# One 64x64 product for both scan directions in the inverse levels of an RWKV mixer, and turns as products with half an identity

## The chip, the cores and the metric

One core of one Trainium2 chip runs the whole step as one program. The metric is the device time of a run in microseconds. Three runs of the kernel before took 1096.77 to 1097.52 us, with a median of 1097.04 us.

## The reference, cut to what matters

Two layers (DEPTH = 2, width 1024) work on 128 context tokens and 256 latent tokens. Each layer has a mixing sublayer (an RWKV-7 scan in both directions, attention and pooling side by side) and a routed mixture of experts. The change lies in the RWKV scan:

```
def _rwkv7_step(S, inp):
    r_t, w_t, k_t, v_t, kk_t, a_t = inp
    sa = jnp.einsum('bshvk,bshk->bshv', S, -kk_t)
    S = S * w_t[..., None, :] + sa[..., None] * (kk_t * a_t)[..., None, :] + v_t[..., None] * k_t[..., None, :]
    y = jnp.einsum('bshvk,bshk->bshv', S, r_t)
    return S, y
```

It runs over the tokens forwards and backwards, for six heads of 64 channels.

## The kernel before, in words

The scan is done in chunks of C = 64 tokens. Inside a chunk the removals (the term `sa`) form a unit triangular system: X is the inverse of the identity minus a strictly triangular 64x64 matrix A, lower triangular in one scan direction and upper triangular in the other. X is built by doubling. At level k (k = 0 to 5) the diagonal blocks of side b = 2^k are known, and the off-diagonal blocks that join two of them are filled in. Level 0 is A itself under a mask; levels 1 to 5 need two products each.

A layer has three steps (s = 0, 1, 2 in `rwkv_step`), each with two chunks per direction. The six heads are three pairs, j = 0, 1, 2. So for each step and each j there are eight 64x64 systems: two heads e, two directions d and two chunks p. Over both layers that makes 2 x 3 x 5 x 3 = 90 turns of a level, called units here. A unit is:

- `first_product(k, j)` on TensorE (PE), L1059: eight 64x64 products of A (`at_m`) with X (`xx`), and behind them two transposes of X, 128x128, L1067. This waits for `x_up`, the previous level's X.
- a copy of both results from PSUM to `ut_m` by ScalarE (ACT), 128x512, recorded at the helper's line L1706. It signals `t_cp`.
- `second_product(k, j)` on PE, L1077: eight 64x64 products of the turned X with the first result.
- on VectorE (DVE) a `copy_predicated` of the second result into X, L2430: 128x256 under the 0/1 mask `lev` of the level, which picks the entries that the level fills. It signals `x_up`.

Every engine works its queue in written order. PE's order in a step is, for each k: first(k,0), second(k-1,2), first(k,1), second(k,0), first(k,2), second(k,1). Other work is put between by hand: transposes of operands for later (`tok`, L1022) at levels 1 and 2, `state_turn` (L1005), the masked products `masked(j)` (L1035 and L1039) at levels 3 to 5, and in the first step of layer 0 pieces of the next layer's modulation (L1221). ACT and DVE carry the copies of those, and ACT also the exponentials for the next step (L1890).

Around the levels: `removals` (PE, L987) computes A and its counterpart for a step, ACT copies A to `at_m` (L1921, signal `at_cp`), DVE makes level 0 (L2400, signal `at_up`). For s = 1 and 2 this is done at the end of the step before, between `values` (L1124). Then two chunks follow one another (`read`, L1152, `solve`, L1169, `outputs`, L1183 and L1196); `solve` uses X as the stationary operand.

GpSimd (POOL) starts X from the identity (L818), scales operands for the steps s > 0 (L772, L776, L780), then the read operand (L789) and issues small DMAs (L824, L829, L835). It too works in written order: for s = 0 the copies of L818, `read_scaled` and the DMA of L824; for s = 1 and 2 the copies, then `scaled`.

A float32 product stands in the trace as two pairs of records, a weight load (PEld) and a matmul each; a transpose stands as one pair. So a unit has 16 + 2 + 16 = 34 matmul records. Of shapes, "64*64 64x64" is a stationary operand of 64 rows and 64 columns and a moving one of 64 rows and 64 columns.

Of the kernel before, what the change touches and what calls it, by code (L numbers as in the profile page):

```python
# [45 lines left out]
C = 64  # L46
# [108 lines left out]
def constants():  # L155
# [34 lines left out]
    level = np.zeros((P, LEVELS, 2, 2, C), f)  # L190
    s2, t2 = np.arange(P)[:, None] % C, np.arange(C)[None, :]
    for k in range(LEVELS):
        b = 1 << k
        same = s2 // (2 * b) == t2 // (2 * b)
        low = same & ((s2 // b) % 2 == 1) & ((t2 // b) % 2 == 0)
        high = same & ((s2 // b) % 2 == 0) & ((t2 // b) % 2 == 1)
        level[:, k, 0, 0], level[:, k, 0, 1], level[:, k, 1, 0], level[:, k, 1, 1] = low, high, high, low
# [13 lines left out]
def build(nc, a, out):  # L211

    y_prompt, y_sample, new_state, new_k, new_v = out
    with ExitStack() as ctx:
# [26 lines left out]
        lev = sb("lev", [P, LEVELS, 4, C], U8)  # L241
# [29 lines left out]
        xx_b = lora_wa[:, :].rearrange("p (j q n) -> p j q n", j=NJ, q=4)  # L271
        lora_g2 = sb("lora_g2", [P, NJ * P])
        pool_w = sb("pool_w", [P, 2, HD])
        route_w = sb("route_w", [P, KT, 20])
        route_b = sb("route_b", [1, 20])
        ctx_k = sb("ctx_k", [P, P])
        ctx_v = sb("ctx_v", [P, P])
# [3 lines left out]
        REGION = 28800  # L281
# [33 lines left out]
        xx_m = view(NJ, 4, C)  # L315
        at_m = view(NJ, 4, C)
        ut_m = view(NJ, 2 * 4, C)
# [11 lines left out]
        s_sum = view(NJ, 2, C)  # L329
        gn_q = v_tok  # L330
# [64 lines left out]
        level = view(LEVELS * 4 * C)  # L395
        rows_end = ring[:, SLOT_OF[PLACE["w13", DEPTH - 1, NE - 1]], 0:2 * D].rearrange("p (k n) -> p k n", k=2)
        state_out = sb("state_out", [P, NJ, P])
# [10 lines left out]
        k_out, v_out, s_out, y_out_s = sem("k_out"), sem("v_out"), sem("s_out"), sem("y_out_s")  # L408
# [22 lines left out]
        kd_up, read_up = sem("kd_up"), sem("read_up")  # L431
# [123 lines left out]
        def fresh_pairs(j, which):  # L555

            return psum[:, 2 * j:2 * j + 2, 2 * which * C:2 * (which + 1) * C].rearrange("p e (d n) -> p d e n", d=2)

# [172 lines left out]
        def _(pool):  # L731
# [51 lines left out]

            def read_scaled(l, s):
# [7 lines left out]
            for l in range(DEPTH):  # L792
# [9 lines left out]
                pool.dma_start(new_v[0, l].rearrange("t h c -> t (h c)"), vp[:, 0, 0:P]).then_inc(v_out, 16)  # L802

                pool.wait_ge(kh_cp, l + 1)
                pool.dma_start(new_k[0, l].rearrange("t h c -> t (h c)"), kh_out).then_inc(k_out, 16)
# [6 lines left out]
                for s in range(3):  # L812
                    for j in range(NJ):
# [4 lines left out]
                        pool.tensor_copy(inverse_of(s)[:, j], half_ident.unsqueeze(1).broadcast_to([P, 4, C])).then_inc(x_init, 1)  # L818
                    if s > 0:
                        scaled(l, s)  # L820
                    if s == 0:
# [37 lines left out]
                for p in range(PASSES):  # L859
# [8 lines left out]
                    if l + 1 < DEPTH and 3 <= p < 3 + SMALL_PARTS:  # L868
                        pool.wait_ge(route_mm, l + 1)
                        pool.wait_ge(si_mm, l + 1)  # L870
                        small_inputs(l + 1, p - 3)
# [11 lines left out]
        def _(pe):  # L883
# [83 lines left out]
            def rwkv_step(l, s):  # L967
# [8 lines left out]
                def removals(of_step, j):  # L976
# [6 lines left out]
                    for which, (lhs, rhs) in enumerate(((1, 2), (2, 1))):  # L983
                        for d in range(2):
                            for e in range(2):
                                for p in range(2):
                                    last = pe.matmul(bank[2 * j + e][rows64(p), (2 * which + d) * C:(2 * which + d + 1) * C],  # L987
# [58 lines left out]
                def first_product(k, j):  # L1046
# [1799 lines left out]
```

## Time and profile before

| what | value |
|---|---|
| runs, median (lowest to highest) | 1097.04 us (1096.77 to 1097.52) |
| span of the profiled execution, first to last instruction | 1098.5 us |
| busy in the span: PE, PEld, DVE, ACT, POOL | 978.4, 592.9, 487.0, 331.6, 125.4 us |
| mean granted TensorE clock | 0.960 of full speed |
| the six level stages together | 131.5 us |

The span is the only time that is shown for the profiled execution itself; it lies 1.5 us above the median of the runs. A busy PE is not a PE at its peak, since matmuls are pipelined and their ends are modelled. What a group costs in a row is therefore read from where the next group starts, and not from its own duration.

### The profile page before, as it was taken

Reading aid. Unit: us, or ns where it says so; the run is one execution under the profiler, and the core shown is the slowest. Engines: PE = TensorE matmul, PEld = TensorE weight load, DVE = VectorE, ACT = ScalarE, POOL = GpSimd, SP = SyncE. Lnnn points to the kernel's source line nnn. Section 1 sums busy time; section 2 is a strip of 40 time slices with the busy share of each in tenths; the row PEclk is TensorE's granted clock in tenths of the full one; section 3 lists DMA queues with packets and bytes.
Section 4 is the critical chain, followed back from the end, with each engine's and each line's share of the span. In section 5 each row is a group of like instructions: output and inputs, shape, how many; then the busy total and the mean of one; then the engine's idle time right before and its main releaser. Section 6 shows DMA issues by size and latency. Waiting matters only on the chain. (4 is left out here: it accounts for less than half of the span.)

```text
span 1098.5 us, 28631 instructions
## 1 busy us (share of the span) xinstructions
PE 978.4 (89%) x12598; PEld 592.9 (54%) x12598; DVE 487.0 (44%) x1282; ACT 331.6 (30%) x766; POOL 125.4 (11%) x164
## 2 busy tenths in 40 slices
PE   4999998999969999998959999899998899999970
PEld 3866666777844753333247566577776465333320
DVE  0103675355564344332154338654556444433217
ACT  1231116545511222111143311465542032221124
POOL 1300000213000001222100000012300000111110
PEclk9999999999999799999989999999998999999995
DMA  9986655301093377999786664100103673799944
GB/s 349 354 233 215 236 186 207 141 4 50 5 286 135 125 259 282 386 375 370 258 294 193 247 225 167 47 3 4 50 4 108 239 260 121 280 376 387 381 169 163
DMA packets 144600, 224.44 MB, mean 204 GB/s; under 512 B 20732, under 2 KB 98793, under 8 KB 143648
## 3 DMA queue, kind: packets, MB, share of 16 engines
q1 hardware_dynamic: 131744, 185.61, 49.4%
q0 software_dynamic: 10592, 29.64, 7.3%
q10 hardware_dynamic: 2128, 7.21, 1.6%
q8 instruction: 106, 1.74, 0.7%
q14 instruction: 30, 0.25, 0.1%
HBM read 216.73 MB, written 21.14 MB: 217 GB/s over the span
## 5 line engine op out<-in xcount | busy, mean ns | idle before, releaser
L1706 ACT ACTIVATE region<-bank 128x512 f32<-128x512 f32 (+3 forms) x322 | 156.7, 512 | 204.5 <-PE bank L1609 73.8
L1583 PE MATMUL bank<-region 128*32 128x512 f32 x1152 | 171.3, 600 | 8.5 <-issue 5.9
L1583 PEld LDWEIGHTS bank<-region 128*32 128x32 f32 x1152 | 48.4, 111 | 111.6 <-issue 111.6
L1308 PE MATMUL bank<-u,ring 128*128 128x384 f32 x320 | 107.3, 489 | 0.0
L1481 PE MATMUL bank<-ring,u 128*128 128x512 f32 x192 | 86.8, 609 | 7.3 <-DVE u L2546 5.9
L1609 PE MATMUL bank<-ring,region 128*32 128x512 f32 x768 | 87.3, 595 | 1.4 <-ACT region L1706 1.4
L1308 PEld LDWEIGHTS bank<-u,ring 128*128 128x128 f32 x320 | 59.5, 190 | 39.8 <-issue 2.3
L1774 ACT ACTIVATE region<-bank 128x384 f32<-128x384 f32 x50 | 23.7, 491 | 170.9 <-PE bank L1308 98.8
L1481 PEld LDWEIGHTS bank<-ring,u 128*128 128x128 f32 x192 | 36.9, 195 | 53.0 <-issue 44.6
L2679 DVE TENSOR_TENSOR region<-region,bank 128x256 f32<-128x256 f32 x24 | 10.1, 421 | 123.9 <-ACT region L2057 95.1
L1315 PE MATMUL bank<-ring,u 128*128 128x384 f32 x192 | 63.8, 487 | 0.0
L2057 ACT ACTIVATE region<-bank 128x256 f32<-128x256 f32 x24 | 9.2, 384 | 163.9 <-PE bank L1583 163.9
L1583 PE MATMUL bank<-ring,region 128*32 128x512 f32 x384 | 56.5, 594 | 0.0
L1221 PE MATMUL bank<-ring,cond 128*32 128x128 f32 x1408 | 46.3, 287 | 10.6 <-DMA region<-y_rows 10.4
L1221 PEld LDWEIGHTS bank<-ring,cond 128*32 128x32 f32 x1408 | 39.7, 115 | 20.6 <-DMA region<-y_rows 11.3
L2685 DVE COPY region<-bank 128x512 f32<-128x512 f32 x24 | 16.6, 692 | 75.3 <-PE bank L1609 75.3
L1315 PEld LDWEIGHTS bank<-ring,u 128*128 128x128 f32 x192 | 35.7, 190 | 24.7 <-issue 1.9
L1609 PEld LDWEIGHTS bank<-ring,region 128*32 128x32 f32 x768 | 23.1, 109 | 46.5 <-issue 46.1
L2430 DVE COPY_PREDICATED region<-lev,bank 128x256 f32<-128x256 uint8 x60 | 26.9, 450 | 41.7 <-PE bank L1077 41.1
L1077 PE MATMUL bank<-region 64*64 64x64 f32 x1440 | 41.8, 230 | 2.8 <-ACT region L1706 2.7
L844 POOL DMA_INDIRECT region<-u_rows,row_in x22 | 22.7, 1033 | 187.9 <-DVE row_in L2667 172.6
L1077 PEld LDWEIGHTS bank<-region 64*64 64x64 f32 x1440 | 29.3, 133 | 18.3 <-issue 12.1
(328 smaller groups left out, 1555.2 us busy)
## 6 DMA issues: line engine op xcount, KB each, us to landing
ring<-in_w_mod SPq DMA_DIRECT2D x48, 1024.0 KB, 8.5
region<-in_moe_w SPq DMA_DIRECT2D x48, 1024.0 KB, 10.7
ring<-in_moe_w SPq DMA_DIRECT2D x48, 1024.0 KB, 11.9
ring<-in_w_in SPq DMA_DIRECT2D x20, 768.0 KB, 7.3
region<-g_rows POOLq DMA_DIRECT2D x4, 1024.0 KB, 5.3
region<-y_rows SPq DMA_DIRECT2D x4, 1024.0 KB, 8.6
ring<-in_w_in SPq DMA_DIRECT2D x12, 256.0 KB, 5.8
ring<-in_w_out SPq DMA_DIRECT2D x4, 768.0 KB, 7.7
```

Source lines behind the costliest of these rows:

```text
L844: pool.indirect_dma_start(xg[:, p % GATHERED, :], None, u_rows, bass.IndirectOffsetOnAxis(row_in[:, p:p + 1], 0), bounds_check=T - 1, oob_ ...
L1077: last = pe.matmul(bank[2 * j + e][rows64(p), d * C:(d + 1) * C], ut_m[rows64(e), j, 4 * d + 2 + p, :], ut_m[rows64(e), j, 4 * p + d, :], ...
L1221: last = pe.matmul(dst[CTILE * q:CTILE * (q + 1), 0:P], cond[:, c, :], w[:, c, tc(q)], start=(c == 0), stop=(c == KT - 1))
L1308: last = pe.matmul(dst[:, 0:T], w[:, c, tc(m)], u[:, c, :], start=(c == 0), stop=(c == KT - 1))
L1315: last = pe.matmul(dst[:, 0:NJ * P], u[:, c, tc(t)], w[:, c, :], start=(c == 0), stop=(c == KT - 1))
L1481: last = pe.matmul(proj_bank(t, half)[:, :], mixed[:, c, tc(t)], w[:, c, :], start=(c == NJ), stop=(c == NJ - 1), skip_group_check=True)
L1583: last = pe.matmul(bank[p % 2][cols, :], xs[:, p % 2, c, cols], of[(p * P + CTILE * q) // CAP][:, c, :], start=(c == 0), stop=(c == KT - 1))
L1609: last = pe.matmul(bank[5 + half][cols, :], hid[:, p % 2, f, cols], of[(p * P + CTILE * q) // CAP][:, f, 512 * half:512 * half + 512], sta ...
L1706: return act.activation(dst, src, ACT.Copy)
L1774: act.activation(dst, arrived(n), func, **scaled_by).then_inc(front_cp, 1)
L2430: dve.copy_predicated(quads(inverse_of(s)[:, j]), lev[:, k, 2:4, :].unsqueeze(2).broadcast_to([P, 2, 2, C]), psum[:, 2 * j:2 * j + 2, 0:2 ...
L2685: dve.tensor_copy(ys[:, b, 512:D], bank[6][:, :]).then_inc(ys_cp, 1)
```

## The change

Both directions' X stand interleaved by column (`xx` has the order j, e, n, d instead of j, d, e, n). At level k the block columns that one direction still needs are those that the other doesn't: direction 0 takes one parity of (column / b), direction 1 the other. So one 64x64 moving operand takes its columns by stride from X of either direction (`grown_cols_of`), and one 64x64 result holds what two held. For this the A of each level is put together from the two directions' A, column block by column block, by five new copies per step on POOL (`level_removals`, 128x384 each, signal `lev_up`, which `first_product` now waits for as well). The two full transposes become four products per unit: stationary 64x128 (X of one direction and one chunk, read with stride 2), moving half an identity, 64x32 (columns by stride), written to PSUM columns by stride. The copy on ACT is 128x256 and the predicated copy on DVE 128x128. The mask has a quarter of its former size.

```
                     pe.wait_ge(x_up, lev_step(l, s, k - 1, j))
-                    for d in range(2):
-                        for e in range(2):
-                            for p in range(2):
-                                pe.matmul(bank[2 * j + p][rows64(e), d * C:(d + 1) * C],
-                                          at_m[rows64(p), j, 2 * d + e, :], xx[rows64(p), j, 2 * d + e, :],
-                                          start=True, stop=True)
+                    pe.wait_ge(lev_up, (LEVELS - 1) * n + k)
+                    for e in range(2):
+                        for p in range(2):
+                            pe.matmul(bank[2 * j + p][rows64(e), 0:C], of_level(k)[rows64(p), j, e * C:(e + 1) * C],
+                                      grown_cols_of(xx, rows64(p), j, e, k), start=True, stop=True)
...
                     for d in range(2):
-                        last = pe.transpose(bank[2 * j + d][:, tc(1)], xx[:, j, 2 * d:2 * d + 2, :].rearrange("p e n -> p (e n)"),
-                                            ident)
+                        for p in range(2):
+                            last = pe.matmul(cols_of(bank[2 * j + p][:, C:2 * C], k, d),
+                                             xx[rows64(p), j, :, :, 1 - d].rearrange("p e n -> p (e n)"),
+                                             cols_of(half_ident[rows64(p), :], k, d), start=True, stop=True)
...
-                    for d in range(2):
-                        for e in range(2):
-                            for p in range(2):
-                                last = pe.matmul(bank[2 * j + e][rows64(p), d * C:(d + 1) * C],
-                                                 ut_m[rows64(e), j, 4 * d + 2 + p, :], ut_m[rows64(e), j, 4 * p + d, :],
-                                                 start=True, stop=True)
+                    for e in range(2):
+                        for p in range(2):
+                            last = pe.matmul(bank[2 * j + e][rows64(p), 0:C], ut_m[rows64(e), j, p, C:2 * C],
+                                             ut_m[rows64(e), j, p, 0:C], start=True, stop=True)
...
+            def level_removals(l, s):
+                pool.wait_ge(at_cp, NJ * (3 * l + s + 1))
+                for k in range(1, LEVELS):
+                    pool.tensor_copy(by_blocks(of_level(k), k), both_removals(at_m, k)).then_inc(lev_up, 1)
...
                     if s > 0:
                         scaled(l, s)
+                    level_removals(l, s)
                     if s == 0:
                         read_scaled(l, s)
...
-                        copy(ut_m[:, j].rearrange("p (b q) n -> p b (q n)", b=2), psum[:, 2 * j:2 * j + 2, 0:4 * C]).then_inc(t_cp, 1)
+                        copy(ut_m[:, j], psum[:, 2 * j:2 * j + 2, 0:2 * C]).then_inc(t_cp, 1)
...
-                        dve.copy_predicated(quads(inverse_of(s)[:, j]), lev[:, k, 2:4, :].unsqueeze(2).broadcast_to([P, 2, 2, C]),
-                                            psum[:, 2 * j:2 * j + 2, 0:2 * C].rearrange("p e (d n) -> p d e n", d=2)).then_inc(x_up, 1)
+                        dve.copy_predicated(grown_cols(inverse_of(s), slice(0, P), j, k), level_cols(k), fresh_cols(j, k)).then_inc(x_up, 1)
...
-                                last = pe.matmul(bank[2 * j][rows, (4 + e) * C:(5 + e) * C], xx[rows, j, 2 * d + e, :],
+                                last = pe.matmul(bank[2 * j][rows, (4 + e) * C:(5 + e) * C], xx[rows, j, e, :, 1 - d],
```

The rest follows from the new order and from room in SBUF: level 0 takes 128x128 in the same way (L2400), the ACT copy of A is written in one run, `state_out` and `pool_w` share one buffer with the context keys and values (so the next layer's small loads wait for `s_out`), the two semaphores of the new keys and values become one, and the region is 960 elements larger.

## Rows read from the trace of the kernel before

**Rows 1.** The page: span, and busy time of each engine.
```profile
span 1098.5 us, 28631 instructions
...
PE 978.4 (89%) x12598; PEld 592.9 (54%) x12598; DVE 487.0 (44%) x1282; ACT 331.6 (30%) x766; POOL 125.4 (11%) x164
```

**Rows 2.** Windows: first and last of six level stages (first row: the columns).
```profile
core 0: us, PE busy (x) PEld busy (x) DVE busy (x) ACT busy (x) POOL busy (x), PEclk, DMA share, GB/s
...
206.50:232.30 25.80, 24.89 (x779) 19.74 (x777) 9.65 (x18) 14.01 (x31) 6.74 (x8) 1.00 0.25 85
...
806.60:827.10 20.50, 20.20 (x652) 15.84 (x651) 12.19 (x27) 12.23 (x21) 0.00 (x0) 1.00 0.02 4
```

**Rows 3.** Timeline of step s = 1, layer 0: start, duration, engine, line (levels 3, 4).
```profile
252.78 0.32 PEld L1059 LDWEIGHTS bank<-lora_wa,region 64*64 64x64 f32 x16 [0.17 <-issue]
...
253.65 0.60 ACT L1706 ACTIVATE region<-bank 128x512 f32<-128x512 f32 x1 [0.38 <-PE bank L1067]
...
254.54 0.32 PEld L1077 LDWEIGHTS bank<-region 64*64 64x64 f32 x16 [0.17 <-issue]
...
254.76 0.21 PEld L1035 LDWEIGHTS bank<-region 64*64 64x64 f32 x8
...
255.07 0.45 DVE L2430 COPY_PREDICATED lora_wa<-lev,bank 128x256 f32<-128x256 uint8 x1 [0.55 <-PE bank L1077]
...
255.39 0.38 PEld L1059 LDWEIGHTS bank<-lora_wa,region 64*64 64x64 f32 x16
...
256.43 0.33 PEld L1059 LDWEIGHTS bank<-lora_wa,region 64*64 64x64 f32 x16
...
256.83 0.20 PEld L1067 LDWEIGHTS bank<-cst,lora_wa 128*128 128x128 f32 x2
...
257.19 0.32 PEld L1077 LDWEIGHTS bank<-region 64*64 64x64 f32 x16 [0.17 <-issue]
...
257.42 0.33 PEld L1059 LDWEIGHTS bank<-lora_wa,region 64*64 64x64 f32 x16
```

**Rows 4.** Timeline: plain products with 128 stationary columns, in the routing and the attention.
```profile
358.88 1.86 PEld L1506 LDWEIGHTS bank<-route_w,u 128*128 128x128 f32 x16
...
172.43 0.71 PE L903 MATMUL bank<-region 64*128 64x128 f32 x8 [0.74 <-ACT mod_raw L1706]
```

**Rows 5.** Groups over the span: PE's waits before second products, loads of transposes.
```profile
L1077 PE MATMUL bank<-region 64*64 64x64 f32 x1440 | 41.8, 230 | 2.8 <-ACT region L1706 2.7
...
L1067 PEld LDWEIGHTS bank<-cst,region 128*128 128x128 f32 x120 | 12.2, 141 | 4.2 <-issue 0.4
```

**Rows 6.** Groups by shape, 200 to 300 us: ACT and DVE operations of both sizes.
```profile
L1706 ACT ACTIVATE region<-bank 128x512 f32<-128x512 f32 x59 | 35.1, 597 | 27.7 <-PE bank L1067 20.0 <-PE bank L1124 5.6 <-PE bank L1022 1.7
...
L1706 ACT ACTIVATE region<-bank 128x256 f32<-128x256 f32 x6 | 2.3, 383 | 0.8 <-PE bank L1022 0.8
...
L2443 DVE TENSOR_TENSOR region<-bank,region 128x256 f32<-128x256 f32 x9 | 3.4, 420 | 0.8 <-PE bank L1152 0.7
...
L2456 DVE TENSOR_TENSOR region<-bank,region 128x128 f32<-128x128 f32 x6 | 1.7, 288 | 0.4 <-PE bank L1183 0.4
```

**Rows 7.** Timeline of POOL, ACT and PE ahead of the first two level stages.
```profile
202.64 1.68 POOL L789 TENSOR_TENSOR region<-region 128x384 f32<-128x384 f32 x2 [27.68 <-ACT region L1890]
...
204.90 1.08 POOL L818 COPY lora_wa<-cst 128x256 f32<-128x256 f32 x3
...
203.42 1.24 ACT L1921 ACTIVATE region<-bank 128x256 f32<-128x256 f32 x3 [0.74 <-PE bank L987]
...
206.51 0.46 PE L1059 MATMUL bank<-region 64*64 64x64 f32 x16
...
236.30 0.39 ACT L1921 ACTIVATE region<-bank 128x256 f32<-128x256 f32 x1 [0.19 <-PE bank L987]
...
244.03 0.46 PE L1059 MATMUL bank<-lora_wa,region 64*64 64x64 f32 x16 [0.23 <-issue]
```

**Rows 8.** One line, L1457: a stationary operand read with stride 2 (min/median/max ns).
```profile
L1457 PEld LDWEIGHTS bank<-cst,mod x8: 87/87/93, 199.5 to 729.0; 128*8 128x8 f32 x8
```

More of the change, by code:

```diff
@@ L189, in constants @@
     strict = (s < tt).astype(f)
-    level = np.zeros((P, LEVELS, 2, 2, C), f)
+    level = np.zeros((P, LEVELS, C), f)
     s2, t2 = np.arange(P)[:, None] % C, np.arange(C)[None, :]
@@ L196, in constants @@
         high = same & ((s2 // b) % 2 == 0) & ((t2 // b) % 2 == 1)
-        level[:, k, 0, 0], level[:, k, 0, 1], level[:, k, 1, 0], level[:, k, 1, 1] = low, high, high, low
+        level[:, k] = low | high
     before = np.stack([s2 < t2, s2 > t2], 1).astype(f)
@@ L313, in build @@
         shared = off[0]
-        xx_m = view(NJ, 4, C)
-        at_m = view(NJ, 4, C)
-        ut_m = view(NJ, 2 * 4, C)
+        xx_m = view(NJ, 4 * C).rearrange("p j (e n d) -> p j e n d", e=2, d=2)
+        at_m = view(NJ, 4 * C).rearrange("p j (d e n) -> p j d e n", d=2, e=2)
+        ut_m = view(NJ, 2, 2 * C)
+        of_level_a = view(2, NJ, 2 * C)
         be_kd = view(2, NJ, 2 * P)
@@ L329, in build @@
         s_sum = view(NJ, 2, C)
+        of_level_b = view(LEVELS - 3, NJ, 2 * C)
         gn_q = v_tok
@@ L394, in build @@
         rows = view(DEPTH, P)
-        level = view(LEVELS * 4 * C)
+        level = view(LEVELS * C)
         rows_end = ring[:, SLOT_OF[PLACE["w13", DEPTH - 1, NE - 1]], 0:2 * D].rearrange("p (k n) -> p k n", k=2)
-        state_out = sb("state_out", [P, NJ, P])
         cst_in, x_in_s, par_in, small_in = sem("cst_in"), sem("x_in"), sem("par_in"), sem("small_in")
@@ L557, in fresh_pairs, with blocks, strided, grown_cols @@
             return psum[:, 2 * j:2 * j + 2, 2 * which * C:2 * (which + 1) * C].rearrange("p e (d n) -> p d e n", d=2)
+        def blocks(of, k, outer, across, within):
+            b = 1 << k
+            dims = [(outer, C // (2 * b)), (across, 2), (within, b)]
+            return [list(x) for x in of.ap[:-1]] + [list(x) for x in dims if x[1] > 1]
+        def strided(of, dims):
+            return bass.AP(of.tensor, of.offset, dims)
+        def grown_cols(xx, rows, j, k):
+            at = xx[rows, j, :, 0, 0:1]
+            return strided(at, blocks(at, k, 4 << k, (2 << k) + 1, 2))
+        def grown_cols_of(xx, rows, j, e, k):
+            at = xx[rows, j, e, 0, 0:1]
+            return strided(at, blocks(at, k, 4 << k, (2 << k) + 1, 2))
+        def cols_of(at, k, bit):
+            b = 1 << k
+            dims = [(2 * b, C // (2 * b)), (1, b)]
+            return strided(at[:, bit * b:bit * b + 1], [list(at.ap[0])] + [list(x) for x in dims if x[1] > 1])
+        def both_removals(at, k):
+            return strided(at[:, :, 0, 0, 0:1], [list(at.ap[0]), [4 * C, at.shape[1]]]
+                           + [list(x) for x in ((2 << k, 2 * C >> k + 1), ((1 << k) + 2 * C, 2), (1, 1 << k)) if x[1] > 1])
+        def by_blocks(at, k):
+            return strided(at[:, :, 0:1], [list(x) for x in at.ap[:-1]]
+                           + [list(x) for x in ((2 << k, 2 * C >> k + 1), (1 << k, 2), (1, 1 << k)) if x[1] > 1])
+        def fresh_cols(j, k):
+            at = psum[:, 2 * j:2 * j + 2, 0:1]
+            return strided(at, blocks(at, k, 2 << k, 1 << k, 1))
+        def first_cols(j):
+            at = psum[:, 2 * j:2 * j + 2, 2 * C:2 * C + 1]
+            return strided(at, blocks(at, 0, 2, C + 1, 1))
+        def level_cols(k):
+            at = lev[:, k, 0:1].unsqueeze(1).broadcast_to([P, 2, 1])
+            return strided(at, blocks(at, k, 2 << k, 1 << k, 1))
+        def of_level(k):
+            return of_level_a[:, k - 1] if k < 3 else of_level_b[:, k - 3]
         def value_bank(j):
@@ L986, in removals @@
                                 for p in range(2):
-                                    last = pe.matmul(bank[2 * j + e][rows64(p), (2 * which + d) * C:(2 * which + d + 1) * C],
+                                    at = (2 * which + abs(which - d)) * C
+                                    last = pe.matmul(bank[2 * j + e][rows64(p), at:at + C],
                                                      of(lhs, j, d, p, of_step)[rows64(e)], of(rhs, j, d, p, of_step)[rows64(e)],
@@ L1920, in removals_in @@
                     act.wait_ge(a_mm, NJ * (l * 3 + of_step) + j + 1)
-                    act.activation(quads(at_m[:, j]), fresh_pairs(j, 0), ACT.Copy).then_inc(at_cp, 1)
+                    act.activation(at_m[:, j], fresh_pairs(j, 0), ACT.Copy).then_inc(at_cp, 1)
                 if s == 0:
@@ L2255, in front @@
                     dve.wait_ge(level_in, 16)
-                    link(dve.tensor_copy(lev[:, :, :, :].rearrange("p a b n -> p (a b n)"), level))
+                    link(dve.tensor_copy(lev[:, :, :].rearrange("p a n -> p (a n)"), level))
                 dve.wait_ge(front_cp, base + 18)
```

35 lines of the change are left out of this document (16 added, 19 removed).

## The prediction

> **What bounds the kernel now.** I read the page first: PE is busy for 89% of a span of 1098.5 us, far above every other engine [rows 1]. Then the windows of the six level stages, the stretches in which the changed code runs: 25.8 us the first and 20.5 us the last, 131.5 us for all six, the four between taking 20.8 to 21.8 us. PE is busy for 96 to 99% of them, DVE and ACT for 37 to 60%, and the granted clock is 1.00, the upper level of 2.4 GHz [rows 2]. A busy PE can still be waiting for its own results, so the third view is the timeline of one stage, read from the start of one group's weight loads to the start of the next [rows 3]:
>
> - first product to turn, 256.43 to 256.83: 0.40 us
> - turn to second product, to 257.19: 0.36 us
> - second product to the next first product, to 257.42: 0.23 us.
>
> A unit so holds PE for 0.99 us. Level 3 runs from 252.78 to 256.43, 3.65 us; three units are 2.98 us and the masked products between them 0.63 (254.76 to 255.39), together 3.61. PE never rests: these levels are bound by what PE issues, not by the chain over ACT and DVE. The chain of the unit that starts at 252.78 ends at 255.52 (0.45 us after 255.07), 2.74 us later, and it is so long only because the second product had to wait for PE's queue: ACT's copy had ended at 254.25, the product began at 254.54. At levels 1 and 2, where ACT has more to copy, and at each stage's end, PE does wait for ACT: 2.7 us over all 90 units [rows 5].
>
> So what counts is PE's issue time per unit, and a little of ACT's. All 90 units lie on the path; what the mixer gains, the later stages pass on, since their weights are fetched as slots come free, relative to PE's own progress.
>
> **The change, part by part.**
>
> *Products.* Eight products become four, twice in a unit. Sixteen records take 0.23 us when their neighbour has the same shape (second to first product), so eight take 0.115 us less each time. First to turn becomes 0.40 - 0.12 = 0.28, second to first 0.11. A gain of 0.23 us per unit.
>
> *Turns.* Two transposes with 128 moving columns become four plain products, eight records, with 128 stationary and only 32 moving columns. Here the number of bytes turned is the same and the number of loads four times as large. The nearest rows for a price:
> - With few moving columns the load sets the pace: sixteen records of 128 stationary and 20 moving columns keep the loads busy for 1.86 us, 0.116 each. A load outlasts its step: two of the old turn take 0.20 us, one alone 0.14, a step of 0.06 and a tail of 0.08 [rows 3, 5]. Less such a tail it is 0.111 us for each [rows 4].
> - With 64 stationary rows two halves of the array work side by side: eight records of 64x128 take 0.71 us in all; one after another, seven steps of 0.111 would take 0.78 us before the last even began [rows 4]. There p alternates as it does in the new turn.
>
> So I take four steps of 0.111, 0.44 us until the last product starts, 0.03 for its 32 columns (64 columns take 0.06, a quarter of 0.23), and the 0.09 to 0.1 that the old turn too leaves empty ahead of products of another shape. From turn to second product: 0.56 us, where it was 0.36. A loss of 0.20 us per unit.
>
> The Trainium skill (TensorE: Matmul & The Clock Gate, Terms) says that the transpose mode makes float32 loads and matmuls four times faster, which speaks against giving it up. By that rule the two 128-column passes of the old turn, 0.2 us, would become some 0.85 us.
>
> The bounds of the turn are 0.24 + 0.12 us (if the loads went at the old turn's step of 0.06 us) and 0.89 + 0.12 us (if the halves took turns). I take the middle value because both of its rows have the very shape of the load.
>
> *Strides.* X is read with stride 2, as moving operand in the first product, as stationary one in the turn and in `solve`. The only strided operand of before is small: eight columns in 87 ns [rows 8], which is no longer than the 0.08 us tail that any load has; nothing there points to a price. I take none; the upper bound is that the first product's columns take twice as long, 0.115 us per unit, or 10 us in all, and that the turn's loads do, which is the 0.89 again.
>
> *Sum on PE.* 0.28 + 0.56 + 0.11 = 0.95 us against 0.99; with the unrounded differences some 0.035 us per unit, times 90: **3.1 us gained**.
>
> *ACT and DVE.* The copy goes from 597 to 383 ns, the predicated copy from 450 by the 132 ns that 128 columns cost DVE elsewhere to about 318 [rows 6]. Where PE is the bound this is hidden: PE has other units for about 0.95 us while one is copied. It shows where PE waits for ACT. There each wait has one or more copies ahead of it, each 0.21 us shorter, against a turn that delivers 0.19 us later: the waits at level 2, some 0.2 to 0.3 us each, vanish, those at the stage's end lose about 0.1 us each. I take **2.1 of the 2.7 us**. Level 0's shorter predicated copy stands ahead of the first `solve` or `read` in four steps: 4 x 0.13 = **0.5 us**.
>
> *POOL.* Thirty new copies of 128x384. POOL's copy of 128x256 costs 0.36 us in a run of three; by size 0.54, at most the 0.84 us of a two-input operation of the same size [rows 7]. They wait for the third ACT copy of A. For s = 0 that ends at 204.66 and PE comes to the first product at 206.51: room of 1.85 us for the first copy, and PE needs another only every 3 us. For s = 1 the copy ends at 236.69 and PE comes at 244.03; s = 2 is like it. So they are hidden, by `gap_rows` in one case and by two chunks' solving in the other; without this cover the first copy would cost 0.5 to 0.8 us a step. What they push back on POOL's queue: in s = 0 the read operand, from 202.64 to about 207.5, wanted by the masked products of level 3 some 13 us later, the DMA of `g_rows` and the next X from the identity; in s = 2 the DMAs of the state and of `g_rows`, by about 10 us, wanted only after the output projection begins. No one waits. The second wait ahead of each first product costs nothing in levels 3 to 5, where X is ready about 1 us early.
>
> *Rest.* The smaller mask shortens one DMA and one DVE cast beside PE's front work; the merged semaphores and the shared buffer only join waits that were over long before. Nothing.
>
> **Sum:** 3.1 + 2.1 + 0.5 = 5.7 us. The profiled execution's 1098.5 becomes 1092.8; the median lies 1.5 us below the span, so 1097.04 becomes **1091.3 us**.
>
> **The rivals.**
>
> 1. *Turns at twice the price* (slower). In place of four load steps there are eight, because the halves of the array take turns or because stride 2 halves the rate of loading. Place: turn to second product, 0.56 + 0.445 = 1.0 us. It decides as soon as the turn costs over 0.07 us more than I take, since the sum gives no more than that back. For it: loads already set the pace, and no row shows a long strided load. Against it: the pairs in [rows 4]. Unit 1.40 us, 0.41 more than before, times 90: 37 us slower, of which shorter copies return about 2: 1132 us. The rule on the transpose mode comes out at the same price. Chance 0.13. A milder form, the strided moving columns at half rate, gives 10.4 - 5.7 = 4.7 us slower, 1102 us. Chance 0.07.
>
> 2. *Loads at the transposes' pace* (faster still): turn to second product stays at 0.36, the unit falls to 0.75, 90 x 0.24 = 21.6 us, and the chain over ACT and DVE then binds at times: 1077 us. For it: a 0.06 us step is in the trace. Against it: that is a transpose's own load. Chance 0.08.
>
> 3. *No change* (within 0.2%): fewer products, more loads, and the gain at ACT's waits eaten by the later turn and by the additional wait on PE's queue: 1095 to 1099 us. For it: the sum on PE is a difference of two nearly equal terms. Chance 0.17.
>
> 4. *The clock falls.* With 32 columns per load PE streams less than now. In all six stages it was granted 1.00, and it was busy without rest [rows 2]; if it fell to the lower level of 1.2 GHz in a quarter of the stages' time, some 30 us would take up to twice as long: 1115 us or more. Chance 0.05.
>
> My own case has 0.50.
>
> **How the numbers follow.** A measurement of this kernel tells 0.2% (2.2 us) from no change. Faster: 0.50 + 0.08 = 0.58; same 0.17; slower 0.13 + 0.07 + 0.05 = 0.25. The range takes in my case, rival 3, the milder strides at its upper end and the fast loads at its lower: 1077 to 1102 us, leaving out the double price and the clock, 0.18. The likeliest case alone, with an error of 0.03 us per unit either way, is 1088.5 to 1094.5 us.
>
> **What would show it.** In the profile after: 720 records each at the two products and 720 at the turn. From first product to turn 0.28 us, from turn to second product 0.56, second to first 0.11; about 1.0 in the middle one is rival 1, 0.4 above 0.28 in the first the strides. Copies of 383 and about 320 ns. PE without a wait for POOL, and the six stages together near 126 us. If the stages shrink by over 15 us, loads are cheaper than the rows say; if they shrink by 5 and the time doesn't, what follows the mixer took it.

## The result and the profile after

The changed kernel is slower: its four runs took 1112.19, 1112.41, 1116.32 and 1156.22 us. The profiled one is that of 1112.41 us (span 1110.6 us, against 1098.5 us of span before [rows 1]). The run of 1156.22 us, at a mean granted clock of 0.902, is more than 1.5% above the fastest, and runs like it are left out of every ratio here. The ratio of the times is 1.0112, with a 95% interval of 1.0066 to 1.0158, so the loss is about 1%; in a second set, with more runs of both kernels, it is 1.0158 (1.0109 to 1.0207). The forecast was 1091.3 us and 1077 to 1102.

Read the page first: span, PE's busy time, and the granted clock in the 40 slices of the span.

```profile
span 1110.6 us, 26942 instructions
...
PE 991.9 (89%) x11698; PEld 615.1 (55%) x11698; DVE 484.7 (44%) x1282; ACT 313.2 (28%) x766; POOL 139.8 (13%) x194
...
PEclk9999999999989999999889999998598979999995
```

PE has 900 matmuls fewer and is busy for 13.5 us more. The clock's line shows where to look: one slice at 5, in the second layer's mixer (the last slice is at 5 in both kernels). The windows of the six level stages (columns as in [rows 2]):

```profile
206.50:231.60 25.10, 24.89 (x628) 21.52 (x626) 9.61 (x18) 10.69 (x31) 10.73 (x16) 1.00 0.26 88
242.70:264.10 21.40, 20.98 (x508) 18.24 (x505) 13.62 (x32) 10.26 (x26) 7.06 (x8) 1.00 0.01 3
276.70:297.10 20.40, 20.19 (x503) 17.67 (x501) 12.47 (x29) 8.94 (x21) 0.00 (x0) 1.00 0.04 15
735.40:756.30 20.90, 20.69 (x502) 17.85 (x495) 9.62 (x18) 10.23 (x27) 10.75 (x16) 1.00 0.02 4
767.70:800.60 32.90, 32.41 (x500) 28.22 (x497) 13.62 (x32) 10.69 (x26) 6.93 (x8) 0.55 0.01 2
...
813.20:833.70 20.50, 20.29 (x508) 17.77 (x503) 12.51 (x29) 9.00 (x21) 0.00 (x0) 1.00 0.03 9
```

Five stages ran at 1.00 and each is a little shorter than before. The fifth, step s = 1 of layer 1, ran at a mean clock of 0.55 and took 32.8 us. Split at the point where the clock changes, the same stage reads:

```profile
767.70:771.10 3.40, 2.97 (x69) 2.54 (x64) 3.15 (x13) 0.77 (x2) 0.00 (x0) 1.00 0.02 5
771.10:800.60 29.50, 29.44 (x435) 25.68 (x435) 10.47 (x20) 9.92 (x24) 6.93 (x8) 0.50 0.01 2
```

From 771.10 to its end the stage is at the lower level, 1.2 GHz, while PE is busy for 29.44 of 29.50 us. The timeline of PE's weight loads shows a unit at either level: lines 1124, 1132 and 1142 are first product, turn and second product.

```profile
251.93 0.21 PEld L1124 LDWEIGHTS bank<-lora_wa,region 64*64 64x64 f32 x8 [0.17 <-issue]
252.21 0.55 PEld L1132 LDWEIGHTS bank<-cst,lora_wa 64*128 64x128 f32 x8
252.80 0.21 PEld L1142 LDWEIGHTS bank<-region 64*64 64x64 f32 x8
252.91 0.21 PEld L1124 LDWEIGHTS bank<-lora_wa,region 64*64 64x64 f32 x8
...
786.82 0.35 PEld L1124 LDWEIGHTS bank<-lora_wa,region 64*64 64x64 f32 x8
787.29 0.93 PEld L1132 LDWEIGHTS bank<-cst,lora_wa 64*128 64x128 f32 x8
788.28 0.30 PEld L1142 LDWEIGHTS bank<-region 64*64 64x64 f32 x8
788.45 0.35 PEld L1124 LDWEIGHTS bank<-lora_wa,region 64*64 64x64 f32 x8
```

At 1.00: 0.28 + 0.59 + 0.11 = 0.98 us a unit. At 0.50: 0.47 + 0.99 + 0.17 = 1.63 us. The copies, in the groups by shape (ACT, DVE, POOL; 200 to 300 us), answer to [rows 6, 7]:

```profile
L1770 ACT ACTIVATE region<-bank 128x256 f32<-128x256 f32 x51 | 19.5, 383 | 28.4 <-PE bank L1132 27.3 <-PE bank L1087 0.8
...
L2491 DVE COPY_PREDICATED region<-lev,bank 128x128 f32<-128x128 uint8 x30 | 13.4, 448 | 22.4 <-PE bank L1142 21.9
...
L844 POOL COPY region<-region 128x384 f32<-128x384 f32 x15 | 7.2, 530 | 43.0 <-ACT region L1985 43.0
```

Where the 12.1 us of the span went: measured from a stage's first weight load to the end of its last predicated copy, the five stages at 1.00 took 107.9 us (110.0 before), the fifth 32.8 (21.8 before), together 8.8 us more; the stretches between stages gave back 2.7; the stretch between the two mixers cost 0.4 and what follows the last stage 5.6 (277.0 us at a mean clock of 0.89, where it was 271.4 at 0.92). Of these 5.6 us, 4.0 lie in the second layer's experts, from their first product to the end of the span (first row before, second after):

```profile
918.21:1098.48 180.27, 143.26 (x1294) 50.13 (x1294) 65.01 (x185) 41.47 (x82) 25.03 (x26) 0.92 0.79 282
926.31:1110.62 184.31, 145.02 (x1294) 51.03 (x1294) 65.00 (x185) 41.44 (x82) 25.02 (x26) 0.90 0.79 276
```

This part does not go with the stages. In all ten profiles of kernels with the merged products, this one and those below, it takes 183.6 to 184.6 us, whether stages fell or not; in the three others made from the kernel before it takes 180.5 to 182.4.

### The profile page after: what moved, and what is told of

The parts are those of the page before. It is cut to its first block and busy times, and to the rows that moved or that the text cites. A ratio compares the mean times of both kernels' runs of the same rounds, so it can differ in the third digit from the quotient of the medians.

```text
span 1110.6 us, 26942 instructions
## 1 busy us (share of the span) xinstructions
PE 991.9 (89%) x11698; PEld 615.1 (55%) x11698; DVE 484.7 (44%) x1282; ACT 313.2 (28%) x766; POOL 139.8 (13%) x194
## 5 line engine op out<-in xcount | busy, mean ns | idle before, releaser
L1770 ACT ACTIVATE region<-bank 128x256 f32<-128x256 f32 (+3 forms) x322 | 137.7, 452 | 225.3 <-PE bank L1673 73.8
L1545 PE MATMUL bank<-ring,u 128*128 128x512 f32 x192 | 89.3, 623 | 10.9 <-DVE u L2606 5.9
L2491 DVE COPY_PREDICATED region<-lev,bank 128x128 f32<-128x128 uint8 x60 | 26.9, 449 | 40.5 <-PE bank L1142 39.6
L1132 PE MATMUL bank<-cst,region 64*128 64x32 f32 x480 | 40.1, 287 | 0.0
L1425 PE MATMUL bank<-u,ring 128*128 128x128 f32 x288 | 36.2, 291 | 2.5 <-ACT u L1819 2.1
## 6 DMA issues: line engine op xcount, KB each, us to landing
ring<-in_moe_w SPq DMA_DIRECT2D x48, 1024.0 KB, 11.5
```

The costliest lines, as they stand in the source:

```text
L1132: last = pe.matmul(cols_of(bank[2 * j + p][:, C:2 * C], k, d), xx[rows64(p), j, :, :, 1 - d].rearrange("p e n -> p (e n)"), cols_of(half_i ...
L1425: last = pe.matmul(tiles_0[m][:, tc(t)], w[:, c, tc(m)], u[:, c, tc(t)], start=(c == 0), stop=(c == KT - 1))
L1545: last = pe.matmul(proj_bank(t, half)[:, :], mixed[:, c, tc(t)], w[:, c, :], start=(c == NJ), stop=(c == NJ - 1), skip_group_check=True)
L1770: return act.activation(dst, src, ACT.Copy)
L2491: dve.copy_predicated(grown_cols(inverse_of(s), slice(0, P), j, k), level_cols(k), fresh_cols(j, k)).then_inc(x_up, 1)
```

## The experiments

My theory after this: at full clock the change gains a little, and a stage that falls to 1.2 GHz does not come back by itself, while the full products would bring it back. Rivals: the fall is a chance of the phase, which any variant repairs; or the change costs time for another reason and the clock is a side effect.

**Four variants beside the kernel after.** The same kernel again, on the same chip as the other three:

> The changed kernel as it is, to see how its time spreads. Clock theory: the changed kernel's own issue time per unit is what was forecast (0.98 us at 2.4 GHz), and the loss is one or more of the six level stages at the granted clock of 0.50 (in the profile after, the second stage of layer 1: 32.8 us, where its twin in layer 0 took 21.3). Then the times go in steps of some 11 us by the number of stages that lie at the low clock: 1097 to 1101 with none, 1109 to 1116 with one, 1120 and more with two, and the run's mean granted clock goes along with them. Rival, the loss is in the work itself (strided operands, the additional wait): all runs lie within a few us of 1112, whatever the clock.

Ratio 1.0158. The six runs took 1113.07 and 1114.17 us at mean clocks of 0.942 and 0.945, then 1118.71 at 0.939 and so on to 1132.29 at 0.921. The time goes with the clock, so the rival of one time whatever the clock is out; clear steps of 11 us do not show (1118.71 lies between two of them). In its profile two stages of layer 1 fell, with the same look as above:

```profile
736.60:768.60 32.00, 31.94 (x489) 27.68 (x487) 9.57 (x18) 10.55 (x27) 10.69 (x16) 0.55 0.01 3
780.70:814.00 33.30, 32.53 (x500) 28.33 (x495) 13.65 (x32) 10.69 (x26) 6.94 (x8) 0.55 0.01 2
```

So which stages fall varies from run to run, and one more fall made the six stages 11.5 us longer (152.2 us against 140.7); that run took 1124.12 us. Next, the turns with more moving columns (`twice` repeats columns; the extra results land in columns that nothing reads):

```
-   last = pe.matmul(cols_of(bank[..][:, C:2 * C], k, d), xx[.., 1 - d], cols_of(half_ident[..], k, d), ..)
+   pe.matmul(bank[..][:, C:3 * C], xx[.., 1], half_ident[..] twice, ..)
+   last = pe.matmul(twice(cols_of(bank[..][:, C:2 * C], k, 1), 2 * C), xx[.., 0], twice(cols_of(half_ident[..], k, 1), 0), ..)
```

> The changed kernel, but each turn product moves more columns: 128 instead of 32 for direction 0 and 64 instead of 32 for direction 1, the additional results going to PSUM columns that nobody reads. The loads of 128 stationary columns, 0.112 us a step, cover most of that: a unit should take 1.00 to 1.08 us where it took 0.98. Clock theory: PE streams more in each unit, none of the six stages falls to 0.50, and the time is 1097 to 1104 us in every run. Rival, the loss is in the work itself: more columns only add, 1112 to 1122 us.

Ratio 1.0067 (1.0040 to 1.0093), 1106.37 us median; in its profile all six stages ran at 1.00, as expected, and took 131.6 us together (131.8 before), with a unit of 1.02 us. The time missed both ranges: twelve runs from 1105.26 to 1111.36 us, less lost than without the columns, but still a loss. So the fall is not all of the loss; 184.1 us in the second layer's experts are another part of it. Then the merged products with the turns left as transposes, and the other way round, the kernel before with only its turns changed:

```
-   for d, p: last = pe.matmul(cols_of(bank[2 * j + p][:, C:2 * C], k, d), xx[p, .., 1 - d], cols_of(half_ident[..], k, d), ..)
+   for d:    last = pe.transpose(bank[2 * j + d][:, C:3 * C], xx[:, .., 1 - d], ident)
-   copy(ut_m[:, j], psum[:, 2 * j:2 * j + 2, 0:2 * C])
+   copy(ut_m[:, j, :, 0:C], psum[:, 2 * j:2 * j + 2, 0:C]); copy(turned_to(j, k), turned_from(j, k))
```

> The changed kernel with its merged products, but the turns as the two 128x128 transposes of before; ACT then copies each unit's results in two operations of 128x128, the second picking the blocks of both transposes. Theory of the turn (the four products with half an identity cost 0.20 us more per unit than two transposes, and give back what the merged products gain): from turn to second product 0.37 us, a unit 0.76 us, 90 x 0.22 = 20 us off the six stages if ACT's two copies (some 0.28 us each) keep pace, 8 us if they bind. PE also streams more per unit than with the products, so clock theory: no stage at 0.50. Together 1077 to 1090 us. Rival, the merged products themselves are what is slow (their columns are picked by stride): no better than 1097.

Missed: 1113.6 us, ratio 1.0095 (1.0054 to 1.0137). At full clock the stages are the shortest of all, as expected (medians of 0.28 + 0.43 + 0.11 = 0.83 us a unit, where I expected 0.76 with a turn of 0.37), but two of the six fell:

```profile
241.00:260.80 19.80, 18.52 (x422) 14.56 (x416) 13.42 (x31) 11.07 (x41) 7.06 (x8) 1.00 0.01 4
275.60:299.90 24.30, 24.04 (x406) 17.31 (x407) 12.04 (x27) 9.92 (x36) 0.00 (x0) 0.65 0.01 3
...
809.20:836.00 26.80, 24.22 (x416) 17.48 (x412) 12.41 (x29) 9.92 (x36) 0.00 (x0) 0.68 0.02 5
```

```
-   for d:    last = pe.transpose(bank[2 * j + d][:, tc(1)], xx[:, j, 2 * d:2 * d + 2, :], ident)
+   for d, p: last = pe.matmul(bank[2 * j + p][:, (2 + d) * C:(3 + d) * C], xx[p, j, 2 * d:2 * d + 2, :], half_ident[p], ..)
```

> The kernel before with one part of the change alone: each unit's two transposes become four products with half an identity, 64 moving columns each, without strides; the eight products stay eight. Theory of the turn: from turn to second product 0.57 to 0.60 us instead of 0.36, a unit 1.2 us, 90 x 0.21 = 19 us slower, 1113 to 1119 us, with no stage at 0.50 since PE streams about as much per unit as before. Rival, the turns cost no more than the transposes: 1097 us.

1118.84 us, ratio 1.0166 (1.0111 to 1.0220): the turn alone (0.59 us to the second product, 0.37 as transposes) lengthens the stages at full clock to 23.8 us and more, as expected. Its first stage had a low stretch as well, of 10.2 us, and came back inside the stage.

**Making every stage fall.** A fall that comes by chance tells little, so I made it come: ahead of each level stage PE starts POOL on a chain of 20 copies and waits for it, 6.3 to 6.4 us a stage (8.1 to 8.2 at step s = 0 in the kernels with the merged products). The edit is the same in five kernels (`base` is what the semaphore counts by then):

```
+   for i in range(20):   # POOL, once per stage
+       pool.wait_ge(head_mm, base + 21 * n + 1 + i)
+       pool.tensor_copy(late[:, :], half_ident).then_inc(head_mm, 1)
...
+   pe.matmul(bank[0][0:C, 4 * C:5 * C], half_ident[0:C, :], half_ident[0:C, :], ..).then_inc(head_mm, 1)
+   pe.wait_ge(head_mm, base + 21 * (n + 1))   # ahead of the stage's first product
```

> The kernel before, with TensorE held idle for an estimated 4 to 9 us ahead of each of the six level stages (20 chained copies on POOL), so that the granted clock has reason to fall at each stage's start. Theory (a stage whose products are halved does not bring the clock back by itself, one with the full products does): the clock may fall to 0.50 at the start of a stage, but it is back at 1.00 within 14 us (before's own longest stretch of 0.50 was 13.7 us), and every stage stays under 30 us. Rival (a stage at 0.50 stays there whatever the products are): where it falls it lasts for the stage, 31 us and more. Second rival (the hold does nothing to the clock): no stretch of 0.50 in a stage.

> The kernel after with the same hold ahead of each level stage. Theory: in most of the six stages, those of layer 0 among them, which have run at 1.00 so far, the clock falls and stays at 0.50 to the end of the stage: stretches of 25 to 34 us, stages of 31 to 36 us, and a span 40 to 70 us above that of the held kernel before. Rival (the phase alone chose the one stage of layer 1, and a fall is repaired in the stage): stretches under 15 us, and a span within 15 us of the held kernel before.

The windows of five stages of the held kernel before (step s = 1 of layer 0, and the four after it; the clock is the third number from the end):

```profile
261.10:284.70 23.60, 22.91 (x648) 17.73 (x650) 10.70 (x20) 13.37 (x26) 8.10 (x12) 0.88 0.01 3
302.90:326.80 23.90, 23.51 (x644) 18.08 (x646) 10.03 (x19) 12.28 (x21) 1.99 (x4) 0.83 0.18 56
767.20:791.50 24.30, 23.98 (x646) 18.14 (x648) 9.64 (x18) 13.27 (x26) 8.40 (x12) 0.83 0.01 3
809.20:832.10 22.90, 22.20 (x647) 17.23 (x649) 10.68 (x20) 13.37 (x26) 8.12 (x12) 0.92 0.02 4
853.70:875.60 21.90, 21.60 (x642) 16.77 (x644) 10.04 (x19) 12.22 (x21) 1.90 (x3) 0.92 0.18 60
```

and of the held kernel after:

```profile
263.60:297.50 33.90, 33.79 (x487) 29.53 (x489) 10.67 (x20) 10.73 (x26) 7.95 (x11) 0.50 0.01 2
317.50:350.80 33.30, 33.21 (x484) 28.95 (x486) 9.87 (x19) 9.14 (x21) 1.93 (x3) 0.50 0.13 40
797.10:831.00 33.90, 33.84 (x485) 29.24 (x487) 9.56 (x18) 10.30 (x26) 8.40 (x12) 0.50 0.01 2
850.00:883.90 33.90, 33.77 (x487) 29.51 (x489) 10.67 (x20) 10.73 (x26) 7.98 (x12) 0.50 0.01 2
904.20:937.50 33.30, 33.18 (x482) 28.92 (x484) 9.87 (x19) 9.11 (x21) 1.96 (x4) 0.50 0.13 40
```

The theory holds in these runs, one of each kernel. Before: no stretch at 0.50 is longer than 10.2 us, and the clock is back inside the stage. After: five of six stages run at 0.50 to the end (the stretches, with the hold, are 37.5 to 41.0 us, longer than I wrote). The span is 1211.5 against 1146.9 us, 64.6 more. The first stage of layer 0 came back in both; it issues more beside its units. The rival of a fall that repairs itself is out for these five stages.

**Which part of the change keeps the clock down.** The held kernels with only one part each, and the held fill. Each ran once; the two with one part ran on another chip than the other three:

> The merged products with the two transposes kept, with TensorE held idle ahead of each level stage as in the held kernels (before held: stretches of 0.50 of 3.4 to 10.2 us, span 1146.9; after held: 37.5 to 41.0 us, span 1211.5). If the half-identity turns keep the clock down, this one comes back like the held kernel before (stretches under 14 us, span under 1150). If the halved products keep it down, it stays like the held kernel after (stretches of 30 us and more in four or five stages, span over 1190). If both share in it, stretches of 17 to 28 us, as the 17.1 us that the unheld kernel with transposes showed twice: this is what I expect, with a span of 1155 to 1185.

> The full products of the kernel before with the turns as half-identity products, held the same way: the fourth corner. If the halved products keep the clock down, it comes back within 14 us, as the unheld one did once (10.2 us), and the span is that of the held kernel before plus some 15 to 20 us for the dearer turns: 1160 to 1172. If the turns keep it down, stretches of 30 us and more, span over 1200.

> The kernel with the turn products moving 128 and 64 columns in place of 32 and 32 (the filled kernel of before), with the same hold. If moved columns are what the clock answers to, the clock is back within 17 us in each stage and the span is within 20 us of the held kernel before; if the filled kernel only met no fall in its profile by chance, its stages stay at 0.50 like those of the held kernel after (31 us and more).

Merged products with transposes (three of its five stages), full products with the new turns (two), and the filled turns (two):

```profile
257.20:278.50 21.30, 20.92 (x407) 15.72 (x409) 10.70 (x20) 11.29 (x41) 8.00 (x12) 0.82 0.01 3
...
775.00:799.30 24.30, 23.95 (x405) 17.22 (x407) 9.31 (x18) 10.87 (x41) 8.45 (x13) 0.68 0.01 3
...
856.40:880.30 23.90, 23.60 (x402) 17.04 (x404) 9.70 (x19) 9.86 (x36) 1.94 (x3) 0.66 0.16 54
```

```profile
262.20:296.30 34.10, 33.73 (x735) 29.37 (x737) 11.17 (x20) 13.70 (x26) 8.11 (x12) 0.66 0.01 3
315.30:348.20 32.90, 32.55 (x732) 28.24 (x734) 10.02 (x19) 12.26 (x21) 1.94 (x3) 0.67 0.12 41
```

```profile
264.20:296.00 31.80, 31.59 (x497) 26.93 (x499) 10.63 (x20) 10.59 (x26) 7.92 (x11) 0.58 0.01 2
314.80:343.70 28.90, 28.66 (x494) 24.23 (x496) 9.91 (x19) 8.95 (x21) 1.92 (x3) 0.65 0.13 46
```

The clock has two levels, so a stage's time at the lower one is 2 x (1 - mean clock) x its length. Summed over the same five stages:

| held kernel | products | turns | us at 1.2 GHz in five stages | span, us |
|---|---|---|---|---|
| before | full | transposes | 29 | 1146.9 |
| merged products alone | halved | transposes | 50 | 1155.2 |
| turns alone | full | half identities | 112 | 1194.6 |
| filled turns | halved | half identities, more columns | 118 | 1200.2 |
| after | halved | half identities | 168, all of it | 1211.5 |

Both parts share in it, as I expected of the merged products alone (stretches up to 20.5 us, a span at the lower end of 1155 to 1185), and the turns have the larger share: 83 of the 139 us come with them alone, 21 with the halved products alone, and the rest only with both. These shares are rough: each is one run, the 168 us are cut off by the ends of the stages, and the turns alone move 64 columns a product where those of the change move 32. I had blamed the halved products and expected the turns alone to come back within 14 us and the span to be 1160 to 1172: missed. The fill missed both of its readings: it shortens the fall and doesn't undo it, so its own profile without a fall, above, may have been luck, though its twelve runs lie within 6.1 us, which is less than one fall costs.

**Looking for a version that gains.** With transposes kept, the second products moving their columns twice; and, instead, every product of levels 1 and 2 issued twice:

```
-   last = pe.matmul(bank[2 * j + e][rows64(p), 0:C], ut_m[.., C:2 * C], ut_m[.., 0:C], ..)
+   last = pe.matmul(bank[2 * j + e][rows64(p), 0:2 * C], ut_m[.., C:2 * C], ut_m[.., 0:C] twice, ..)
```

> The merged products with the two transposes kept, and the second products moving their 64 columns twice (the second copy lands in columns that are no longer read). Theory: the extra columns cost 0.1 us a unit at most beside the kernel with transposes alone (steady levels of 3.15 to 3.27 us become 3.2 to 3.5), and bring the clock back sooner than its 17 us; 1085 to 1103 us, below the kernel before on the same chip or level with it. Rival (the columns do nothing for the clock): 1101 to 1124, as the kernel with transposes had.

Missed: 1117.97 us, ratio 1.0121 (1.0074 to 1.0167), a time in the rival's range. The falls in its stages shrank to 6.8 us, twice, but its steady levels (3.41 to 3.47 us, where they were 3.15 to 3.27 without the extra columns and 3.64 to 3.74 before) give about half of the gain back, and in its profile 92 us of low clock lay outside the stages (the last stretch of the span not counted), where the kernel with transposes had 65.

```
-   for e in range(2):                                   # both products
+   for e in range(2) if k > 2 else (0, 1, 0, 1):
```

> The merged products with transposes, and in levels 1 and 2 of each stage every product issued twice (the same result written again). If the products in the first two levels decide whether the clock comes back, no stretch of 0.50 in a stage is over 10.2 us, the stages take 19 to 22 us in place of up to 26.7, and the time is 1093 to 1106 (kernel before on such chips: 1102 to 1105 median). If it makes no difference to the clock, 1103 to 1125, as the kernel with transposes had.

1099.89 us against 1101.42, ratio 0.9990 (0.9959 to 1.0021): no difference, within what I wrote, and with all six stages at 1.00 (two of them):

```profile
279.30:299.50 20.20, 19.43 (x511) 15.58 (x507) 12.16 (x29) 9.86 (x36) 0.00 (x0) 1.00 0.03 11
...
768.40:788.90 20.50, 19.90 (x518) 15.97 (x512) 12.93 (x30) 11.20 (x41) 7.08 (x8) 1.00 0.01 3
```

The six stages took 126.5 us, 5.4 fewer than before (the first took 24.4, longer than I wrote). In its profile the first stage began 3.7 us later than before's (a longer low stretch ahead of it), and what follows the last stage took 274.5 us, 3.1 more, at the same mean clock of 0.92. Since its profile had no fall, and it was not run with the hold, it does not show whether the doubled products bring a fallen clock back. No version of mine beats the kernel before.

**The predicated copy by itself.** The kernel after, in the stages s = 0, with one more copy ahead of each real one, of another form in each level:

> The kernel after with one more copy on VectorE ahead of each of the real ones in the stage s=0 of both layers, into columns that are dead there; no theory of the whole time, only the mean duration of each form. Predicated copy as the real one, 128x128 into every second column (level 1): 448 ns, the control. Half of it, 128x64 (level 2): 320 ns if the time goes by elements, 448 if it is a fixed cost. 128x128 into adjacent columns from adjacent columns (level 3): 318 ns if it is the stride that costs, 448 if not. The form of the kernel before, 128x256 into adjacent columns (level 4): 450 ns. A plain copy of 128x128 with the strides of the real one (level 5): 290 ns.

Lines 613 to 624 are the added copies of levels 1 to 5 (200 to 250 us, so three of each):

```profile
L621 DVE COPY_PREDICATED region<-lev,bank 128x256 f32<-128x256 uint8 x3 | 1.4, 454 | 0.6 <-PE bank L1162 0.6
...
L613 DVE COPY_PREDICATED region<-lev,bank 128x128 f32<-128x128 uint8 x3 | 1.3, 448 | 6.5 <-PE bank L1162 6.5
...
L619 DVE COPY_PREDICATED region<-lev,bank 128x128 f32<-128x128 uint8 x3 | 0.9, 310 | 1.0 <-PE bank L1162 1.0
L616 DVE COPY_PREDICATED region<-lev,bank 128x64 f32<-128x64 uint8 x3 | 0.9, 302 | 4.5 <-PE bank L1162 4.5
L624 DVE COPY region<-bank 128x128 f32<-128x128 f32 x3 | 0.9, 293 | 0.4 <-PE bank L1162 0.4
```

128 elements into adjacent columns take 310 ns; 128 into every second column, with a mask and a source that are strided as well, take 448, as long as 256 adjacent ones (454); 64 of the strided ones take 302. The strided form pays twice for each element: (448 - 302) / 64 = 2.3 ns, against (454 - 310) / 128 = 1.1. A plain copy with the same strides takes 293; the plain adjacent copies of the kernel after, 221 ns for 128x60 and 692 for 128x512, put 128 columns at an estimated 292, so no price shows. Which of the three strides costs was not separated.

## Why the prediction was wrong, by its own steps

- **The clock (rival 4, chance 0.05)** is the step that failed most: the sum took the clock of 1.00 as given for the new work. In the profile after, 29.4 of the 140.7 us in the stages ran at 1.2 GHz, a fifth, and the fallen stage took 11.0 us more than before; the rival had named a quarter and 1115 us or more. From a clock of 1.00 and a PE that never rests [rows 2] I concluded that the stages are safe. Those rows say that the old work keeps the clock; they don't say how near it is to losing it, and PE's busy share is 99% and more in stages at the lower level too. Nor does every fall follow a pause. In the kernel with the added copies, in a stage without any of them (s = 2 of layer 1), the clock fell after 9.9 us at 1.00 in which PE was busy throughout, and stayed low to the end:

```profile
819.50:829.40 9.90, 9.90 (x198) 8.34 (x194) 5.27 (x17) 4.97 (x12) 0.00 (x0) 1.00 0.04 14
829.40:846.40 17.00, 16.94 (x298) 15.42 (x298) 7.17 (x13) 4.13 (x9) 0.00 (x0) 0.50 0.01 3
```

  The rows for a better guess were there: the change halves the records of both products and moves 32 columns where 128 moved, and all of this work lies in the six stages. The range left this case out knowingly.
- **Products:** 0.28 and 0.11 us, as forecast. **Turn:** 0.59 to 0.60 for 0.56; eight loads take 0.55 us, in pairs every 0.11 to 0.12 as the rows had it. The small miss counts, because the term was a difference of near equals. By the medians of the three steps in the stages at 1.00 a unit is 0.284 + 0.598 + 0.111 = 0.993 us, and before it was 0.397 + 0.369 + 0.229 = 0.995. So of the 3.1 us on PE some 0.2 came (90 x 0.002).
- **Strides on PE (rival 1):** as forecast, no price. From turn to second product the turns alone, without strides, take 0.59 us, those of the change 0.60; from first product to turn it is 0.28 us, where strided columns at half rate would have given 0.40.
- **ACT's waits:** PE's idle time ahead of second products went from 2.7 us [rows 5] to the row below: 1.7 gained, 2.1 forecast. Of the 1.7 some 0.6 lie in the fallen stage, where PE is slower.

```profile
L1142 PE MATMUL bank<-region 64*64 64x64 f32 x720 | 33.1, 257 | 1.1 <-ACT region L1770 1.0
```

- **The predicated copy:** 448 ns, not 318. The step took a price for columns from another operation and set the stride at nothing; the copies above show that the strides cost as much as the halving saves. So the 0.5 us of level 0 did not come.
- **POOL:** 530 ns a copy for 0.54, and no wait of PE on it in the profile: as forecast.
- **Sum at full clock:** five stages gained 2.1 us, which is an estimated 2.6 for six; the working said 5.7. That is hardly more than the 2.2 us that the prediction took as the least that can be told, and less than the 4.0 us lost in the second layer's experts.
- **The rest, put at nothing,** costs the 4.0 us in the second layer's experts that the section on the result shows. By the two rows there PE is busy for 1.8 us more, at a lower mean clock, and idle for 2.3 us more. One fetch of 1 MB of expert weights, issued 65 us into that part, lands after 15.1 us where it took 10.8. The loss comes with the merged products or what goes with them (the copies, the larger region, the shared buffer), since the turns alone take 180.7 us there, and 182.4 held; which of these it is stays open.
- **"What the mixer gains, the later stages pass on"** fails in layer 0 as well: its output projection waits for weights that come when they come. Before, that wait is the first row, and ended at 321.2 us; in the second run of the kernel after, whose stages ended 0.6 us sooner, it is the second, and ended at 321.2 us again. In the first run it took 5.0 us in two waits, the last of which ended at 323.9.

```profile
PE bank L1481 <- DMA ring<-in_w_out: 1.1, 1, 1.1
```

```profile
PE bank L1545 <- DMA ring<-in_w_out: 3.0, 1, 3.0
```

- **The transposes:** from turn to second product it is 0.59 us against 0.37 as transposes beside the full products, and 0.60 against 0.43 beside the merged ones; giving them up costs 0.22 and 0.17 us. The Trainium skill (TensorE: Matmul & The Clock Gate, Terms) has the transpose mode four times faster for float32. The 0.85 us that the prediction estimated by it did not come, as the turn's eight loads take 0.55; but they move 32 columns and not 128, so no run here tries the factor itself.

What stays open: why a given stage falls in one run and not in another, and what in the lighter work loses the clock. In the profile after, PE was busy for 2.97 of the 3.40 us ahead of the fall; the kernel with the added copies fell in three stages, one of them in layer 0. Also open is what makes the low clock outside the stages vary (the last stretch not counted, 58 us of it in the profile before and 65 in the one after): no run here separates it.

## What to carry to other kernels

An engine that is busy without rest, at full clock, is no promise that lighter work in its place keeps the clock: when a change halves the moved columns and adds loads, price a fall for the whole stage, and try it by forcing an idle gap ahead of it, which makes a rare event happen in every stage. When a term of the sum is the difference of two nearly equal times, its own error decides the sign, so look for what else the change does. Price a strided operand by an operation of its own kind. And compare the parts of the kernel that the change does not touch as well: here 3 to 4 us of the loss lay there in every kernel with the merged products.

## What the runs showed of the hardware

- The granted clock can stay at 0.50 for a whole stage of 29.5 us in which PE is busy for 29.44. The Trainium skill (TensorE: Matmul & The Clock Gate, Part 1: The HAM clock gate) puts the clock down to how busy PE has been; by the profile's own busy time this stage and the ones at 1.00 are alike, so that column is no guide to it here. It also fell from 1.00 in the middle of a stage, after 9.9 us in which PE was busy throughout.
- A unit at half clock takes 1.63 us and not twice 0.98, so a stage of 20 to 21 us that falls for almost all of its length costs 11 to 12 us more.
- A predicated copy of float32 from PSUM with strided operands takes 448 ns for 128 elements and 310 without strides; a plain copy with the strides takes 293 ns.
